# The opening of a two-block transformer kernel in another order: x ahead of the modulation weights, sums and splits moved on three engines

## The chip, the cores and the metric

The program runs on one NeuronCore of a Trainium2 chip. The time is the device time of one execution in microseconds (us). The engines are PE (TensorE), DVE (VectorE), ACT (ScalarE), POOL (GpSimd) and SP (SyncE, which here issues most of the loads). Each engine runs its own instructions in the order in which they are written, and they meet at semaphores.

## What is computed

Two transformer blocks run one after the other on 512 tokens of width 1024. Only the start of the first block bears on this change:

```python
mod = jax.nn.silu(c) @ ada_w[layer] + ada_b[layer]
shift1, scale1, gate1, shift2, scale2, gate2 = [m[:, None, :] for m in jnp.split(mod, 6, axis=-1)]
u = rms_norm(h, norm1_g[layer]) * (1 + scale1) + shift1
z = u @ w_in[layer]
q_a, kc, vc, ksl, vsl, kwn, vwn, g_a, q_b, k_b, v_b, m_a, m_b = jnp.split(z, split_at, axis=-1)
...
```

After it come two kinds of attention over `z`, an MLP, and the second block with its own attention, a gated recurrence and a mixture of 32 experts. All of that is the same in both kernels.

## The kernel before

The function `front` computes everything up to the first block's attention. The order of work is written out by hand, one function for each engine.

**Modulation.** `shift1` and `scale1` have 1024 values each. They are made in four units of 512 values, `units = [(1, 0), (0, 0), (1, 1), (0, 1)]`: unit 0 and unit 2 are the two halves of `scale1`, unit 1 and unit 3 those of `shift1`. A unit needs 2 MB of `ada_w`, loaded by `unit(u)` in two pieces (unit 0) or four (the others). DVE adds it up in `add_up(u)`, which is eight instructions over 128x512, each linked to the one before it: one L780 and seven L782. `add_part(u, j)` is one piece of that. Then PE sums over the partitions in `spread_out(u)` (L1031), and DVE writes the result beside the bias in `to_columns(u)` (L802 for a shift, L804 and L805 for a scale). The biases have come through `cols`, two copies at L1002 and L1003.

**The normed rows.** x lies in `C.h`, four tiles of 128 tokens, loaded by four DMAs. ACT squares and sums each tile (L674), DVE turns the sums into variances (L1000, `ssq`), POOL takes the power, and ACT scales the rows (L679, into `xn`, whose memory the trace calls `sig`). PE transposes them: 16 transposes (L1181) for the first four column blocks, 16 more (L1191) for the last four, and then ACT or DVE applies scale and shift (`take`, L684 and L811) and ACT rounds to the high part (`split`, L692). DVE subtracts to get the low part (`u_low`, L370, output `u_low`).

**The projection.** Products are made of three matmuls of high and low parts (`matmul3`, L377 to L379). The weights `w_in` come in half steps of four row blocks: `weights(i)` loads half i into `raw[i % 2]`, which the trace calls `p_raw`; ACT makes the high part in `w_high_of(i)` (L670, `p_hi`), DVE the low part in `w_low_of(i)` (L370, `p_lo`). PE runs `first_half(0)`, then `spread_out(2)`, the other transposes and `spread_out(3)`, then `first_half(1)` and, from then on, `half(2)`, `half(3)` and so on. `fill` puts a few matmuls without use of their result ahead of both first halves (L145). Half 2 and the later ones are loaded when the buffer is free: half 2 waits for `half_used`, which `first_half(0)` sets.

PE's conditions around the change are these: the transposes wait for `cols_kept`, which DVE sets after the two copies, since both use one PSUM bank; `first_half(0)` waits for `w_low_of(0)` and for `u_low(0)`; `take(0)` waits for `to_columns(0)` and `to_columns(1)`; `spread_out(3)` waits for the sums of unit 3 and for `to_columns(2)`; the second half of `take` waits for `to_columns(3)`.

Of the kernel before, what the change touches and what calls it, by code (L numbers as in the profile page):

```python
# [450 lines left out]
def front(nc, C, M, A, B, s, uT, high, lowT):  # L451
# [31 lines left out]
    with Scope(nc) as s:  # L483
# [27 lines left out]
        rows_in, cols_turned, v_ready, v_copied, v_out = [sem(n) for n in ("rows_in", "cols_turned", "v_ready", "v_copied", "v_out")]  # L511
# [17 lines left out]
        with nc.Block() as block:  # L529
            @block.sync  # L530
            def _(sp):
# [3 lines left out]
                def unit(u):  # L535
                    m, n = units[u]
                    src = eights(ada_w, m * D + 512 * n, 512)
                    for j, (k0, k1) in enumerate(PIECES[u]):
                        sp.dma_start(wbuf[u][:, k0:k1, :], src[:, k0:k1, :]).then_inc(ada_in[u][j], 16)

                def weights(i):
                    first = 0
                    for col, n in w[i // 2][0]:
                        src = w_in[512 * (i % 2):512 * (i % 2) + 512, col:col + n].rearrange("(k p) n -> p k n", p=P)
                        sp.dma_start(raw[i % 2][:, :, first:first + n], src).then_inc(w_landed[i % 2], 16)
                        first += n
                unit(0)
                for j in range(NT):
                    sp.dma_start(C.h[:, j, :], A["x"][0, P * j:P * j + P, :]).then_inc(x_in[j], 16)
                weights(0)  # L550
                unit(1)
                unit(2)
                unit(3)
                weights(1)
                for i, n in enumerate("kv"):
                    sp.wait_ge(summed, 1)
                    for f in range(2):
# [78 lines left out]
            def _(act):  # L636
# [30 lines left out]
                def w_high_of(i):  # L667
                    n = sum(c for _, c in w[i // 2][0])
                    act.wait_ge(w_landed[i % 2], 16 * (i // 2 + 2))
                    nc.scalar.activation(hi[i % 2][:, :, 0:n], raw[i % 2][:, :, 0:n], ACT.Copy).then_inc(w_high, 1)  # L670

                for j in range(NT):
                    act.wait_ge(x_in[j], 16)
                    nc.scalar.activation(xn[:, j, :], C.h[:, j, :], ACT.Square, accum_out=ssq[:, j:j + 1]).then_inc(squares, 1)  # L674
                act.wait_ge(v_out, 32)
                w_high_of(0)
                act.wait_ge(rstd_ready, 1)
                for j in range(NT):
                    nc.scalar.activation(xn[:, j, :], C.h[:, j, :], ACT.Copy, scale=rstd[:, j:j + 1]).then_inc(xn_ready, 1)  # L679

                def take(k):
                    act.wait_ge(turned, k + 1)
# [86 lines left out]
            def _(dve):  # L769
# [19 lines left out]
                def add_up(u):  # L789
                    for j in range(len(PIECES[u])):  # L790
                        add_part(u, j)

                def u_low(k):
                    dve.wait_ge(high_ready, k + 1)
                    low(v, lowT[:, k, :], uT[:, k, :], high[:, k, :]).then_inc(low_dve, 1)

                def to_columns(u):
                    (m, n), c = units[u], slice(4 * units[u][1], 4 * units[u][1] + 4)
                    bias = C.cols1[:, 8 * m + 4 * n:8 * m + 4 * n + 4]
                    dve.wait_ge(spread, u + 1)  # L800
                    if m == 0:
                        v.tensor_tensor(M[0].shift[0][:, c], mod_ps[u][:, 0:4], bias, ALU.add).then_inc(columns, 1)  # L802
                    else:
                        ch.link(v.tensor_tensor(t_[:, :], mod_ps[u][:, 0:4], bias, ALU.add))  # L804
                        v.scalar_tensor_tensor(out=M[0].scale[0][:, c], in0=t_[:, :], scalar=1.0,  # L805
                                               in1=C.cols1[:, 56 + 4 * n:60 + 4 * n], op0=ALU.add, op1=ALU.mult).then_inc(columns, 1)
# [7 lines left out]
                def w_low_of(i):  # L814
                    n = sum(c for _, c in w[i // 2][0])
                    dve.wait_ge(w_high, i + 1)
                    low(v, lo[i % 2][:, :, 0:n], raw[i % 2][:, :, 0:n], hi[i % 2][:, :, 0:n]).then_inc(w_low, 1)
# [177 lines left out]
                v.tensor_scalar(C.tri_neg[:, :], C.later[:, :], -1.0, None, ALU.add)  # L995
                v.tensor_scalar(C.ones_neg[:, :], C.ones[:, :], -1.0, None, ALU.mult)
                v.tensor_scalar(C.ban_turned[:, :], C.later[:, :], -1.0, BIG, ALU.add, ALU.mult)
                add_up(0)
                dve.wait_ge(squares, NT)
                v.tensor_scalar(ssq[:, :], ssq[:, :], 1.0 / D, EPS, ALU.mult, ALU.add).then_inc(var_ready, 1)  # L1000
                dve.wait_ge(cols_turned, 2)
                ch.link(v.tensor_copy(C.cols1[:, :], cols_ps[:, 0:P]))  # L1002
                ch.link(v.tensor_copy(C.cols2[:, :], cols_ps[:, P:2 * P]))  # L1003
                dve.sem_inc(cols_kept, 1)
                to_columns(0)
                add_up(1)
                w_low_of(0)
                to_columns(1)
                for j in range(4):
                    add_part(2, j)  # L1010
                    u_low(j)
                add_up(3)
                w_low_of(1)
                to_columns(2)
                to_columns(3)
                take(4)
# [2665 lines left out]
```

## Time and profile before

| | |
|---|---|
| median of three runs | 1832.65 us (1831.44 to 1833.43) |
| the profiled execution | 1826.66 us, of which the span is 1824.9 us |
| PE busy | 1686.6 us, 92% of the span |
| DVE busy | 771.2 us, 42% |
| ACT busy | 503.1 us, 28% |
| POOL busy | 186.0 us, 10% |
| mean granted TensorE clock | 0.983 |

The profile is of one execution. Times in its rows count from the start of the span. Busy time is a share of the whole span. The opening that the change touches is the first 60 us, about 3% of it. A start time and a duration, both in us, stand at the head of each row of a timeline; the brackets at its end tell how long the engine was idle before it and what ended that. A row merges like instructions that follow one another.

### The profile page before, as it was taken

How to read it: one execution, taken by the hardware profiler on the slowest of the kernel's cores; microseconds unless marked ns; L12 is line 12 of the kernel's file. 1: busy time of each engine (PE TensorE's matmuls, PEld its weight loads, DVE VectorE, ACT ScalarE, POOL GpSimd, SP SyncE). 2: the span in 40 equal slices, each digit the busy share in tenths (PEclk: the TensorE clock that was granted, in tenths of full speed). 3: DMA queues.
4: the chain of work that ended last, by engine and by line, in shares of the span. 5: the costliest groups of instructions: out<-in, count | busy, mean ns of one | idle time of the engine just before them, and what ended most of it. 6: DMA issues, size and time to landing. Idle time of an engine off the chain costs nothing. (4 is left out here: it accounts for less than half of the span.)

```text
span 1824.9 us, 21240 instructions
## 1 busy us (share of the span) xinstructions
PE 1686.6 (92%) x8216; PEld 1143.9 (63%) x8217; DVE 771.2 (42%) x1319; ACT 503.1 (28%) x820; POOL 186.0 (10%) x244
## 2 busy tenths in 40 slices
PE   6999999999999999999999999989899999998772
PEld 4788887766776878878877778777533333333220
DVE  6344324768776677423344555353411111111114
ACT  4322324545313222312234433343111111110001
POOL 1020000000111221200003000002111111110101
PEclk9999999989999999999999999999999999999996
DMA  9424220025534677222221321107999997999995
GB/s 304 113 70 138 70 93 1 1 93 184 187 114 162 231 276 253 71 97 99 100 73 35 93 88 59 62 1 288 421 419 419 420 391 297 420 418 420 419 420 212
DMA packets 114533, 366.31 MB, mean 201 GB/s; under 512 B 21759, under 2 KB 25003, under 8 KB 89843
## 3 DMA queue, kind: packets, MB, share of 16 engines
q1 hardware_dynamic: 107199, 351.25, 51.3%
q0 software_dynamic: 5760, 9.02, 1.4%
q10 hardware_dynamic: 1460, 4.49, 0.6%
q8 instruction: 75, 1.23, 0.3%
q14 instruction: 39, 0.32, 0.1%
HBM read 359.85 MB, written 16.84 MB: 206 GB/s over the span
## 5 line engine op out<-in xcount | busy, mean ns | idle before, releaser
L2380 PE MATMUL x_gpa<-x_ring,x_Ta 128*64 128x512 f32 x608 | 138.0, 605 | 14.3 <-DMA x_ring<-in_w_expert_gate_dram 10.3
L2380 PE MATMUL x_upa<-x_ring,x_Ta 128*64 128x512 f32 x608 | 136.8, 599 | 14.1 <-DMA x_ring<-in_w_expert_up_dram 14.0
L2380 PEld LDWEIGHTS x_gpa<-x_ring,x_Ta 128*64 128x64 f32 x608 | 46.1, 139 | 103.2 <-issue 101.2
L2380 PEld LDWEIGHTS x_upa<-x_ring,x_Ta 128*64 128x64 f32 x608 | 46.1, 138 | 102.4 <-issue 102.4
L370 DVE TENSOR_TENSOR p_lo<-p_raw,p_hi 128x2048 fp32r<-128x2048 f32 (+1 forms) x20 | 44.8, 2238 | 138.9 <-ACT p_hi L670 138.9
L377 PE MATMUL fr_p<-p_hi,u_high 128*128 128x512 f32 x224 | 89.1, 398 | 0.2 <-DVE p_lo L370 0.2
L378 PE MATMUL fr_p<-p_lo,u_high 128*128 128x512 f32 x224 | 88.0, 393 | 0.0
L379 PE MATMUL fr_p<-p_hi,u_low 128*128 128x512 f32 x224 | 88.0, 393 | 0.0
L2442 ACT ACTIVATE x_siga<-x_gpa 128x512 f32<-128x512 f32 x19 | 11.3, 597 | 253.8 <-PE x_gpa L2380 253.8
L2405 PE MATMUL x_y0a<-x_ring,x_aTa 128*64 128x512 f32 x304 | 72.8, 599 | 5.4 <-ACT x_aTa L2447 4.5
L670 ACT ACTIVATE p_hi<-p_raw 128x2048 fp32r<-128x2048 f32 (+1 forms) x20 | 37.5, 1873 | 127.5 <-DMA p_raw<-in_w_in_dram 127.5
L2405 PE MATMUL x_y1a<-x_ring,x_aTa 128*64 128x512 f32 x304 | 71.8, 592 | 0.0
L2432 DVE TENSOR_TENSOR x_siga<-x_siga,x_gpa 128x512 f32<-128x512 f32 x19 | 13.0, 686 | 137.8 <-ACT x_siga L2442 137.8
L2456 DVE TENSOR_TENSOR x_outa<-x_y0a,gates 128x512 f32<-128x512 f32 x19 | 13.1, 691 | 134.6 <-PE x_y1a L2405 134.6
L2435 DVE TENSOR_TENSOR x_acta<-x_siga,x_upa 128x512 f32<-128x512 f32 x19 | 13.1, 687 | 125.3 <-PE x_upa L2380 125.3
L3293 POOL TENSOR_TENSOR hT<-hT 128x512 f32<-128x512 f32 x32 | 47.7, 1491 | 154.4 <-ACT hT L3281 151.4
L2447 ACT ACTIVATE x_aTa<-x_apa 128x512 f32<-128x512 f32 x19 | 11.3, 597 | 169.1 <-PE x_apa L2390 169.1
L370 DVE TENSOR_TENSOR w_lo0o<-w_raw0o,w_hi0o 128x2048 fp32r<-128x2048 f32 x10 | 22.9, 2291 | 80.0 <-ACT w_hi0o L3338 80.0
L377 PE MATMUL mp<-uh,w_hi0m 128*128 128x512 f32 x128 | 51.5, 402 | 3.7 <-DVE w_lo0m L370 2.2
L377 PE MATMUL mp<-uh,w_hi1m 128*128 128x512 f32 x128 | 51.1, 399 | 0.0
L379 PE MATMUL mp<-uh,w_lo0m 128*128 128x512 f32 x128 | 49.9, 390 | 0.0
L378 PE MATMUL mp<-u_low,w_hi0m 128*128 128x512 f32 x128 | 49.9, 390 | 0.0
(828 smaller groups left out, 3939.0 us busy)
## 6 DMA issues: line engine op xcount, KB each, us to landing
x_ring<-in_w_expert_gate_dram SPq DMA_DIRECT2D x64, 1024.0 KB, 25.9
x_ring<-in_w_expert_up_dram SPq DMA_DIRECT2D x64, 1024.0 KB, 27.6
x_ring<-in_w_expert_down_dram SPq DMA_DIRECT2D x64, 1024.0 KB, 26.1
p_raw<-in_w_in_dram SPq DMA_DIRECT2D x18, 1024.0 KB, 5.1
adaw0m<-in_w_ada_dram SPq DMA_DIRECT2D x6, 2048.0 KB, 10.6
adaw1m<-in_w_ada_dram SPq DMA_DIRECT2D x6, 2048.0 KB, 9.3
ada_first<-in_ada_w_dram SPq DMA_DIRECT2D x8, 1024.0 KB, 5.1
w_raw0m<-in_mlp_w_dram SPq DMA_DIRECT2D x8, 1024.0 KB, 7.2
```

The costliest lines, as they stand in the source:

```text
L370: return v.tensor_tensor(out, x, high.bitcast(F32), ALU.subtract)
L377: nc.tensor.matmul(ps, ah, bh, start=start, stop=False)
L378: nc.tensor.matmul(ps, ah, bl, start=False, stop=False)
L379: return nc.tensor.matmul(ps, al, bh, start=False, stop=stop)
L670: nc.scalar.activation(hi[i % 2][:, :, 0:n], raw[i % 2][:, :, 0:n], ACT.Copy).then_inc(w_high, 1)
L2380: mm = nc.tensor.matmul(ps[CAP * f:CAP * f + CAP, :], self.xT[:, k, CAP * f:CAP * f + CAP], w[m + f][k // 4][:, k % 4, :], start=(k == 0), ...
L2405: mm = nc.tensor.matmul(self.yps[n][CAP * f:CAP * f + CAP, :], self.aT[:, k, CAP * f:CAP * f + CAP], w[4 + f][half][:, 2 * (k % 2) + n, :] ...
L2432: ch.link(self.nc.vector.tensor_tensor(self.sig[:, :], self.sig[:, :], self.gps[:, :], ALU.mult))
L2435: ch.link(self.nc.vector.tensor_tensor(self.act[:, :], self.sig[:, :], self.ups[:, :], ALU.mult))
L2442: self.nc.scalar.activation(self.sig[:, :], self.gps[:, :], ACT.Sigmoid).then_inc(self.sig_ready, 1)
L2456: self.nc.vector.tensor_tensor(self.out[:, cols], self.yps[n][:, :], self.M.gate[1][:, cols], ALU.mult).then_inc(self.out_ready[n], 1)
L3293: pool.tensor_tensor(hT[:, b, :], hT[:, b, :], hT[:, b, :], ALU.mult).then_inc(squared, 1)
```

## The change

Three engines get another order. SP loads x first, then units 0 and 1, then both first halves of the weights (`weights(0)`, `weights(1)`), then units 2 and 3. ACT scales the normed rows ahead of `w_high_of(0)`. DVE waits for the squares and writes the variances ahead of `add_up(0)`; the copies of the biases now lie in the middle of unit 1's sums; the low part of block j lies ahead of piece j of unit 2; `w_low_of(1)` lies ahead of `add_up(3)`. No instruction of computing is added or removed, and PE's own order stays.

```diff
--- before.py
+++ after.py
@@ -544,14 +544,14 @@
                         src = w_in[512 * (i % 2):512 * (i % 2) + 512, col:col + n].rearrange("(k p) n -> p k n", p=P)
                         sp.dma_start(raw[i % 2][:, :, first:first + n], src).then_inc(w_landed[i % 2], 16)
                         first += n
-                unit(0)
                 for j in range(NT):
                     sp.dma_start(C.h[:, j, :], A["x"][0, P * j:P * j + P, :]).then_inc(x_in[j], 16)
+                unit(0)
+                unit(1)
                 weights(0)
-                unit(1)
+                weights(1)
                 unit(2)
                 unit(3)
-                weights(1)
                 for i, n in enumerate("kv"):
                     sp.wait_ge(summed, 1)
                     for f in range(2):
@@ -672,11 +672,11 @@
                 for j in range(NT):
                     act.wait_ge(x_in[j], 16)
                     nc.scalar.activation(xn[:, j, :], C.h[:, j, :], ACT.Square, accum_out=ssq[:, j:j + 1]).then_inc(squares, 1)
-                act.wait_ge(v_out, 32)
-                w_high_of(0)
                 act.wait_ge(rstd_ready, 1)
                 for j in range(NT):
                     nc.scalar.activation(xn[:, j, :], C.h[:, j, :], ACT.Copy, scale=rstd[:, j:j + 1]).then_inc(xn_ready, 1)
+                act.wait_ge(v_out, 32)
+                w_high_of(0)
 
                 def take(k):
                     act.wait_ge(turned, k + 1)
@@ -995,22 +995,25 @@
                 v.tensor_scalar(C.tri_neg[:, :], C.later[:, :], -1.0, None, ALU.add)
                 v.tensor_scalar(C.ones_neg[:, :], C.ones[:, :], -1.0, None, ALU.mult)
                 v.tensor_scalar(C.ban_turned[:, :], C.later[:, :], -1.0, BIG, ALU.add, ALU.mult)
-                add_up(0)
                 dve.wait_ge(squares, NT)
                 v.tensor_scalar(ssq[:, :], ssq[:, :], 1.0 / D, EPS, ALU.mult, ALU.add).then_inc(var_ready, 1)
+                add_up(0)
+                for j in range(2):
+                    add_part(1, j)
                 dve.wait_ge(cols_turned, 2)
                 ch.link(v.tensor_copy(C.cols1[:, :], cols_ps[:, 0:P]))
                 ch.link(v.tensor_copy(C.cols2[:, :], cols_ps[:, P:2 * P]))
                 dve.sem_inc(cols_kept, 1)
+                for j in range(2, 4):
+                    add_part(1, j)
                 to_columns(0)
-                add_up(1)
                 w_low_of(0)
                 to_columns(1)
                 for j in range(4):
+                    u_low(j)
                     add_part(2, j)
-                    u_low(j)
+                w_low_of(1)
                 add_up(3)
-                w_low_of(1)
                 to_columns(2)
                 to_columns(3)
                 take(4)
```

On SP the head of the queue, where all loads of the opening are issued, reads so before (`h` is x, `fr_ada_53` to `fr_ada_56` are units 0 to 3, `p_raw` the weight halves):

```order
L533 DMA fr_c<-in_c_dram 128x8 x2
L539 DMA fr_ada_53<-in_ada_w_dram 128x4x512 x2
L549 DMA h<-in_x_dram 128x1024 x4
L545 DMA p_raw<-in_w_in_dram 128x4x256
L545 DMA p_raw<-in_w_in_dram 128x4x128
L539 DMA fr_ada_54<-in_ada_w_dram 128x2x512 x4
L539 DMA fr_ada_55<-in_ada_w_dram 128x2x512 x4
L539 DMA fr_ada_56<-in_ada_w_dram 128x2x512 x4
L545 DMA p_raw<-in_w_in_dram 128x4x256
L545 DMA p_raw<-in_w_in_dram 128x4x128
L558 DMA fr_cw1k<-in_cmp_k_w_dram 64x32x64 x2
L558 DMA fr_cw1v<-in_cmp_v_w_dram 64x32x64 x2
```

and now:

```order
L533 DMA fr_c<-in_c_dram 128x8 x2
L548 DMA h<-in_x_dram 128x1024 x4
L539 DMA fr_ada_53<-in_ada_w_dram 128x4x512 x2
L539 DMA fr_ada_54<-in_ada_w_dram 128x2x512 x4
L545 DMA p_raw<-in_w_in_dram 128x4x256
L545 DMA p_raw<-in_w_in_dram 128x4x128
L545 DMA p_raw<-in_w_in_dram 128x4x256
L545 DMA p_raw<-in_w_in_dram 128x4x128
L539 DMA fr_ada_55<-in_ada_w_dram 128x2x512 x4
L539 DMA fr_ada_56<-in_ada_w_dram 128x2x512 x4
L558 DMA fr_cw1k<-in_cmp_k_w_dram 64x32x64 x2
L558 DMA fr_cw1v<-in_cmp_v_w_dram 64x32x64 x2
```

The loads of x have moved ahead of unit 0, and the second pair of `p_raw` loads from behind units 2 and 3 to ahead of them. What follows `fr_cw1v` is as before.

On DVE the stretch from the last constant to the first low part of u reads so before (`fr_acc` are the sums of a unit, `fr_ssq` the variances, `p_lo_49` the low part of weight half 0):

```order
L997 TENSOR_SCALAR ban_turned<-later 128x128
L780 TENSOR_SCALAR fr_acc<-fr_ada_53,silu_c 128x512
L782 SCALAR_TENSOR_TENSOR fr_acc<-fr_ada_53,silu_c,fr_acc 128x512 x7
L1000 TENSOR_SCALAR fr_ssq<-fr_ssq 128x4
L1002 COPY cols<-fr_p 128x128
L1003 COPY cols<-fr_p 128x128
L804 TENSOR_TENSOR fr_t<-fr_e,cols 128x4
L805 SCALAR_TENSOR_TENSOR scale<-fr_t,cols 128x4
L780 TENSOR_SCALAR fr_acc<-fr_ada_54,silu_c 128x512
L782 SCALAR_TENSOR_TENSOR fr_acc<-fr_ada_54,silu_c,fr_acc 128x512 x7
L370 TENSOR_TENSOR p_lo_49<-p_raw,p_hi 128x4x384
L802 TENSOR_TENSOR shift<-fr_p,cols 128x4
```

and now:

```order
L999 TENSOR_SCALAR fr_ssq<-fr_ssq 128x4
L780 TENSOR_SCALAR fr_acc<-fr_ada_53,silu_c 128x512
L782 SCALAR_TENSOR_TENSOR fr_acc<-fr_ada_53,silu_c,fr_acc 128x512 x7
L780 TENSOR_SCALAR fr_acc<-fr_ada_54,silu_c 128x512
L782 SCALAR_TENSOR_TENSOR fr_acc<-fr_ada_54,silu_c,fr_acc 128x512 x3
L1004 COPY cols<-fr_p 128x128
L1005 COPY cols<-fr_p 128x128
L782 SCALAR_TENSOR_TENSOR fr_acc<-fr_ada_54,silu_c,fr_acc 128x512 x4
L804 TENSOR_TENSOR fr_t<-fr_e,cols 128x4
L805 SCALAR_TENSOR_TENSOR scale<-fr_t,cols 128x4
L370 TENSOR_TENSOR p_lo_49<-p_raw,p_hi 128x4x384
L802 TENSOR_TENSOR shift<-fr_p,cols 128x4
```

The variances have moved from behind the eight instructions on `fr_ada_53` to ahead of them, and the copies into `cols` from ahead of the sums over `fr_ada_54` to their middle.

Further on, the stretch of DVE that holds the sums of units 2 and 3 reads so before (`p_lo_50` is the low part of weight half 1):

```order
L780 TENSOR_SCALAR fr_acc<-fr_ada_55,silu_c 128x512
L782 SCALAR_TENSOR_TENSOR fr_acc<-fr_ada_55,silu_c,fr_acc 128x512
L370 TENSOR_TENSOR u_low<-uT,u_high 128x512
L782 SCALAR_TENSOR_TENSOR fr_acc<-fr_ada_55,silu_c,fr_acc 128x512 x2
L370 TENSOR_TENSOR u_low<-uT,u_high 128x512
L782 SCALAR_TENSOR_TENSOR fr_acc<-fr_ada_55,silu_c,fr_acc 128x512 x2
L370 TENSOR_TENSOR u_low<-uT,u_high 128x512
L782 SCALAR_TENSOR_TENSOR fr_acc<-fr_ada_55,silu_c,fr_acc 128x512 x2
L370 TENSOR_TENSOR u_low<-uT,u_high 128x512
L780 TENSOR_SCALAR fr_acc<-fr_ada_56,silu_c 128x512
L782 SCALAR_TENSOR_TENSOR fr_acc<-fr_ada_56,silu_c,fr_acc 128x512 x7
L370 TENSOR_TENSOR p_lo_50<-p_raw,p_hi 128x4x384
```

and now:

```order
L370 TENSOR_TENSOR u_low<-uT,u_high 128x512
L780 TENSOR_SCALAR fr_acc<-fr_ada_55,silu_c 128x512
L782 SCALAR_TENSOR_TENSOR fr_acc<-fr_ada_55,silu_c,fr_acc 128x512
L370 TENSOR_TENSOR u_low<-uT,u_high 128x512
L782 SCALAR_TENSOR_TENSOR fr_acc<-fr_ada_55,silu_c,fr_acc 128x512 x2
L370 TENSOR_TENSOR u_low<-uT,u_high 128x512
L782 SCALAR_TENSOR_TENSOR fr_acc<-fr_ada_55,silu_c,fr_acc 128x512 x2
L370 TENSOR_TENSOR u_low<-uT,u_high 128x512
L782 SCALAR_TENSOR_TENSOR fr_acc<-fr_ada_55,silu_c,fr_acc 128x512 x2
L370 TENSOR_TENSOR p_lo_50<-p_raw,p_hi 128x4x384
L780 TENSOR_SCALAR fr_acc<-fr_ada_56,silu_c 128x512
L782 SCALAR_TENSOR_TENSOR fr_acc<-fr_ada_56,silu_c,fr_acc 128x512 x7
```

Each `u_low` has moved ahead of its piece of unit 2, and `p_lo_50` ahead of the sums over `fr_ada_56`.

## Rows read from the trace of the kernel before

**Rows 1.** Waits of PE from 59 us on: who waited <- for whom: us, times, longest.

```profile
PE x_upa L2380 <- DMA x_ring<-in_w_expert_up_dram: 14.0, 9, 2.2
...
PE fr_p L377 <- DVE p_lo L370: 0.2, 1, 0.2
```

**Rows 2.** Timeline of DVE, opening: start, us, line, output<-inputs xcount [idle before <-releaser].

```profile
7.38 0.49 DVE L780 TENSOR_SCALAR fr_acc<-fr_ada,silu_c 128x512 f32<-128x512 f32 x1
7.91 5.48 DVE L782 SCALAR_TENSOR_TENSOR fr_acc<-fr_ada,silu_c,fr_acc 128x512 f32<-128x512 f32 x7
17.07 0.17 DVE L1000 TENSOR_SCALAR fr_ssq<-fr_ssq 128x4 f32<-128x4 f32 x1 [3.68 <-ACT sig L674]
17.63 0.29 DVE L1002 COPY cols<-fr_p 128x128 f32<-128x128 f32 x1 [0.39 <-PE fr_p L1174]
...
21.13 4.69 DVE L782 SCALAR_TENSOR_TENSOR fr_acc<-fr_ada,silu_c,fr_acc 128x512 f32<-128x512 f32 x6 [0.15 <-DMA fr_ada<-in_ada_w_dram]
25.74 1.75 DVE L370 TENSOR_TENSOR p_lo<-p_raw,p_hi 128x1536 fp32r<-128x1536 f32 x1
27.78 0.16 DVE L802 TENSOR_TENSOR shift<-fr_p,cols 128x4 f32<-128x4 f32 x1 [0.29 <-PE fr_p L1031]
...
29.58 0.69 DVE L370 TENSOR_TENSOR u_low<-uT,u_high 128x512 fp32r<-128x512 f32 x1 [0.45 <-ACT u_high L692]
...
36.60 0.78 DVE L780 TENSOR_SCALAR fr_acc<-fr_ada,silu_c 128x512 f32<-128x512 f32 x1
...
44.47 0.15 DVE L804 TENSOR_TENSOR fr_t<-fr_e,cols 128x4 f32<-128x4 f32 x1
...
46.03 0.16 DVE L802 TENSOR_TENSOR shift<-fr_e,cols 128x4 f32<-128x4 f32 x1 [1.21 <-PE fr_e L1031]
```

**Rows 3.** Timeline of ACT, opening.

```profile
12.21 0.32 ACTq L645 DMA_DIRECT2D fr_rows<-in_g_mlstm_head_dram  x1
12.58 1.06 ACT L674 ACTIVATE sig<-h 128x1024 f32<-128x1024 f32 x1 [2.88 <-issue]
...
28.04 0.78 ACT L684 ACTIVATE uT<-fr_e,shift,scale 128x512 f32<-128x512 f32 x1 [3.98 <-DVE shift L802]
...
38.18 1.49 ACT L670 ACTIVATE p_hi<-p_raw 128x1536 fp32r<-128x1536 f32 x1 [4.70 <-DMA p_raw<-in_w_in_dram]
...
55.23 1.92 ACT L670 ACTIVATE p_hi<-p_raw 128x2048 fp32r<-128x2048 f32 x1 [5.23 <-DMA p_raw<-in_w_in_dram]
```

**Rows 4.** Timeline of PE, opening.

```profile
21.09 0.66 PE L1181 MATMUL fr_e<-ident,sig 128*128 128x128 f32 x2 [2.00 <-ACT sig L679]
...
24.60 0.63 PE L1181 MATMUL fr_p<-ident,sig 128*128 128x128 f32 x2
25.88 1.87 PE L1031 MATMUL fr_p<-ones,fr_acc 128*128 128x1 f32 x8 [0.64 <-DVE fr_acc L782]
...
31.31 0.80 PE L377 MATMUL fr_p<-u_high,p_hi 128*128 128x512 f32 x1
...
40.07 0.95 PE L1031 MATMUL fr_e<-ones,fr_acc 128*128 128x1 f32 x8
...
41.79 1.04 PE L1191 MATMUL fr_p<-ident,sig 128*128 128x128 f32 x8
44.97 1.02 PE L1031 MATMUL fr_e<-ones,fr_acc 128*128 128x1 f32 x8 [2.14 <-DVE scale L805]
47.16 3.38 PE L145 MATMUL fr_e<-ban,ident 128*128 128x512 f32 x4 [1.17 <-DVE uT L811]
49.56 1.42 PE L377 MATMUL fr_p<-u_high,p_hi 128*128 128x512 f32 x1
...
59.52 0.50 PE L377 MATMUL fr_p<-p_hi,u_high 128*128 128x512 f32 x1 [0.18 <-DVE p_lo L370]
```

**Rows 5.** Stretches ahead of the second half: PE, PEld, DVE, ACT, POOL busy (instructions), granted clock (PEclk), DMA, GB/s.

```profile
47.10:49.50 2.40, 2.34 (x4) 0.98 (x5) 2.00 (x4) 2.36 (x5) 0.00 (x0) 0.60 1.39 168
49.50:51.00 1.50, 1.50 (x4) 0.89 (x3) 1.29 (x2) 0.50 (x1) 0.00 (x0) 0.50 1.15 145
```

## The prediction

> **What bounds the kernel now.** I read the waits of PE first, since PE is busy for 92% of the span. From 59 us on PE waits for loads only in the expert stage, 14.0 us on the up weights being the largest sum, and for DVE's weight split in the front just once, 0.2 us [rows 1]. Those expert loads are themselves issued behind earlier work of PE. So whatever moves the moment at which PE starts `half(2)`, at 59.52 [rows 4], moves the end by the same amount. The question is what sets that moment.
>
> I then read the opening's timelines, DVE first. From 17.07 to 46.03 DVE works almost without a break: the brackets in these rows add up to small gaps, 0.39, 0.15, 0.29, 0.45 and 1.21 [rows 2]. Its sums of the modulation units are what PE and ACT wait for: PE is idle for 2.14 ahead of `spread_out(3)` at 44.97 and for 1.17 ahead of the fill at 47.16, both on DVE [rows 4], and ACT starts `take(0)` at 28.04 after 3.98 of waiting for `to_columns(1)` [rows 3]. Ahead of 17.07 DVE has time: it does `add_up(0)` from 7.38 to 13.39 and then waits 3.68 for ACT's squares [rows 2]. That is the one wide gap, and unit 0 is summed in front of it at no cost.
>
> Loads come close second: weight half 2 has landed by 55.23 [rows 3], and its split ends in the 0.18 for which PE waits at 59.52 [rows 4]. So this path lies only 0.2 us behind PE's own.
>
> **Part 1: variances ahead of `add_up(0)`.** DVE now stands at the wait for the squares from about 7.3 on, with all sums queued behind it. When do the squares come? ACT issues its small loads until 12.53 and starts the first square at 12.58, its idle time put down to issue and not to x [rows 3]. Before, the fourth square could start by 15.9 at the latest, since DVE had all four at 17.07 [rows 2], a square and its sum taking 1.1 to 1.2; so x and unit 0 together, the first 4 MB of the queue, had landed by 15.9. With x first it lands earlier than that, but ACT's issues still hold the first square at 12.58. Four squares at about 1.05 end at 16.8 instead of 17.0, and I take 0.1 to 0.3 for the gain. So `add_up(0)`, 6.0 us long (7.38 to 7.91 + 5.48), begins at about 17.1 instead of 7.38. Unit 0 is now the second of the same 4 MB and lands by 15.9, before it is wanted. The whole 6.0 us falls into the stretch in which DVE has no gaps.
>
> **Part 2: the way to the first low part.** From 17.1: `add_up(0)` to 23.1, half of unit 1 (one of 0.5 and three of 0.78, the 0.78 being 4.69 over six [rows 2]) to 25.9, two copies to 26.6, the other half to 29.7, `to_columns(0)` to 30.1, weight split 0, 1.75, to 31.8. The copies and columns waited before (0.39 and about as much again) and don't now, which is where part of the 6.0 comes back. But PE transposes only once the copies are done, at 26.6. Its 16 transposes took from 21.09 to 25.2, 4.1 us, then paced by ACT about as much as by PE [rows 4]. I take 4.0, to 30.7, and 1.9 for `spread_out(1)` (25.88 to 27.75), to 32.6. Thus `to_columns(1)` comes at 32.7 against 27.78: 4.9 later. Bounds: if PE does the transposes and the sums at the speed of the later rows (eight in 1.04 at 41.79, four sums in 1.02), `to_columns(1)` follows DVE's own 31.8, so 4.0; if something adds to the 32.7, at most the half us of a wait between engines, so 5.4. ACT's scaled rows, which now come 1.4 earlier, are ready by 22.6 and gain nothing, since the transposes wait for the copies.
>
> **Part 3: low parts ahead of unit 2's pieces.** `u_low(0)` still comes 1.80 behind `to_columns(1)` (27.78 to 29.58), as ACT must take and split first. Before, piece 0 of unit 2 (0.5 + 0.78, 1.3 us) ran in that wait; now it stands behind. So 1.3 us more of DVE's work lies on the path, and the 1.8 is idle. The later low parts hide ACT as before: ACT needs some 1.4 per block, DVE 2.2.
>
> **Part 4: weight split 1 ahead of `add_up(3)`.** From `u_low(0)` to the end of both it was 14.9 us (29.58 to 44.47) and is the same 14.9 in the other order. Half 1 of the weights lands earlier than its 38.18 of before [rows 3], since it is loaded ahead of units 2 and 3, and is wanted at 42.8. PE wants its split only at 49.56, so having it early gives nothing. The columns of unit 2 come as late as before after it.
>
> **Part 5: the loads.** SP's queue holds the same bytes up to the compression weights. Unit 3 now lands last of them, at about the 38.2 at which half 1 did, and is wanted at about 44.5. Half 2 of the weights waits for `first_half(0)`: PE starts that at about 36.3, 8.8 long, so it ends at 45.1; SP reached this load at about 44.5. Its landing moves from 55.2 by 0.6 at most, and PE is late by far more. No cost as long as parts 1 to 3 cost over 1 us.
>
> **Sum.** 4.9 (unit 0 in the full stretch, less the gaps closed) + 1.3 (piece 0 uncovered) = 6.2 later for `to_columns(2)`, 50.7 instead of 44.47, and so for `to_columns(3)`, 52.2 instead of 46.03, and for `first_half(1)`, 55.8 instead of 49.56. PE has done its second transposes by 47.8 (42.8 before plus 5.0), so it waits longer, not less. At `half(2)` the 0.2 of waiting for its weight split goes, which leaves +6.0. The profiled execution took 1826.66, its span 1824.9 and 1.8 around it; it becomes 1832.7. The median of the three runs, 1832.65, lies 6.0 above that one execution by chance of the run, so against it I forecast 1838.7.
>
> **What the clock may add.** Ahead of the second half PE ran at a granted clock of 0.60 and then 0.50, which is 1.2 GHz, until 51.0, after 2.14 and 1.17 of idling [rows 4, 5]. Now the first idle stretch is 47.8 to 51.2, 3.4 us. If the clock is down for all of fill, `spread_out(3)` (1.87 as at 25.88 instead of 1.02) and some 3 us of `first_half(1)`, this adds up to 2.9; if it never falls, some 1.4 is saved (0.7 of the fill, 0.7 of the 1.5 us at 0.50). I take nothing. The Trainium skill, "TensorE: Matmul & The Clock Gate", section "Why this matters for your kernels", says that gaps between bursts of matmuls bring the clock down, so it speaks for the upper side; by it alone the sum would be nearer +8 to +9. By that rule the trace agrees, with 0.60 and 0.50 behind two short waits.
>
> **Rivals.** A change within 0.2%, 3.7 us, can't be told from none.
>
> *The clock falls longer* (10%): +8.9, 1841.5, worked out above. For it speaks the longer idling, against it that the clock was down before too.
>
> *The clock stays up* (9%): +4.0 to +4.6, with the transposes at full speed (+4.0 instead of +4.9) about +3.7; I give 1836.8.
>
> *The squares come early* (6%): if ACT's 2.88 of idling at 12.58 were a wait for x after all, the squares could end by about 12, and `add_up(0)` would run when unit 0 lands, from 12.4. Saves 4.6: +1.4, 1834.1. Against it stands the row of ACT's last issue, 12.21 + 0.32, right ahead of the first square [rows 3].
>
> *The loads set `half(2)`, not DVE* (6%, the other side, not slower): if DVE's path had slack, the start of `half(2)` would be the landing at 55.23 and the splits behind it, the same bytes as before, and what is won ahead of it could not exceed the 0.2 of waiting. 1832.5. It would decide if `first_half(1)` could start by 49.9, that is if `to_columns(3)` came by 46.3. DVE's rows leave no room for that, unless the 6.0 of unit 0 found a gap of its size.
>
> **How the numbers follow.** The forecast has 69%, with its own bounds of +4.9 to +7.4 (parts 1 and 2: -0.9 and +0.5; the clock, in part: -0.5 and +1). Slower by over 0.2%: the forecast, the long fall and most of the third, 84%. Same: the squares, most of the loads and a part of the third, 12%. Faster, from a draw of runs or a cause that I don't see: 4%. The range leaves out the loads and squares at the lower end and only what exceeds the upper clock case: 1834.5 to 1842.0.
>
> **What would show it.** In the profile after: DVE idle from about 7.3 to 16.9, the first L780 at about 17.1; PE's L1181 from about 26.7 and no wait for ACT between; `u_low(0)` at about 34.5; L1031 for unit 3 at about 51.2; the first L377 of the second half at 55 to 57; the first of `half(2)` at 65 to 66 without a wait for `p_lo`; from there on PE's rows shifted as they are. Wrong it would be if L780 began before 14, or if the second half began by 52, or if the later stages took back the shift.

## The result, and the profile after

The changed kernel is slower: 1839.87 us median of 13 runs (1834.87 to 1844.90) against 1832.65 (1830.80 to 1838.41), a ratio of 1.0033 with a 95% interval from 1.0022 to 1.0044, which is 4.0 to 8.1 us. The ratio is the recorded one and not the quotient of the two medians, which lie 7.2 us apart. A second set of 12 runs later gave 1838.69 and a ratio of 1.0029 (1.0012 to 1.0045). The profiled execution took 1837.99, its span 1836.2.

The page shows the same 8216 matmuls as before and the same work on DVE. PE is busy for 1693.5 us in place of 1686.6, at a mean granted clock of 0.978 in place of 0.983 in these two executions:

```profile
span 1836.2 us, 21240 instructions
PE 1693.5 (92%) x8216; PEld 1150.4 (63%) x8217; DVE 771.2 (42%) x1319; ACT 503.0 (27%) x820; POOL 184.7 (10%) x244
```

DVE is busy for 771.2 us as before. These are its rows in the opening of the changed kernel (start, us, line, output<-inputs, and in brackets the idle time ahead and its releaser), to be read against [rows 2]:

```profile
16.82 0.17 DVE L999 TENSOR_SCALAR fr_ssq<-fr_ssq 128x4 f32<-128x4 f32 x1 [9.56 <-ACT sig L674]
...
17.42 5.48 DVE L782 SCALAR_TENSOR_TENSOR fr_acc<-fr_ada,silu_c,fr_acc 128x512 f32<-128x512 f32 x7
22.81 0.48 DVE L780 TENSOR_SCALAR fr_acc<-fr_ada,silu_c 128x512 f32<-128x512 f32 x1
...
25.69 0.29 DVE L1004 COPY cols<-fr_p 128x128 f32<-128x128 f32 x1
...
31.64 0.16 DVE L802 TENSOR_TENSOR shift<-fr_p,cols 128x4 f32<-128x4 f32 x1
33.37 0.69 DVE L370 TENSOR_TENSOR u_low<-uT,u_high 128x512 fp32r<-128x512 f32 x1 [1.57 <-ACT u_high L692]
...
49.52 0.15 DVE L804 TENSOR_TENSOR fr_t<-fr_e,cols 128x4 f32<-128x4 f32 x1
...
51.07 0.16 DVE L802 TENSOR_TENSOR shift<-fr_e,cols 128x4 f32<-128x4 f32 x1 [1.21 <-PE fr_e L1034]
```

DVE's one gap has grown from 3.68 to 9.56 us, and the sums of unit 0, which stood ahead of it, stand behind it. ACT's row says why the gap does not end sooner: its first square still follows its own issues, 12.53 against 12.58 in [rows 3], though x was loaded first.

```profile
12.53 1.06 ACT L674 ACTIVATE sig<-h 128x1024 f32<-128x1024 f32 x1 [2.87 <-issue]
...
31.90 0.78 ACT L684 ACTIVATE uT<-fr_e,shift,scale 128x512 f32<-128x512 f32 x1 [6.63 <-DVE shift L802]
```

PE's rows, to be read against [rows 4]: the first transposes, the sums of units 1 and 3, the fill and the first product of the second half, and the first product of `half(2)`:

```profile
26.46 0.66 PE L1184 MATMUL fr_e<-ident,sig 128*128 128x128 f32 x2 [1.64 <-issue]
...
29.47 0.64 PE L1184 MATMUL fr_p<-ident,sig 128*128 128x128 f32 x2
29.90 1.71 PE L1034 MATMUL fr_p<-ones,fr_acc 128*128 128x1 f32 x8
...
50.01 1.02 PE L1034 MATMUL fr_e<-ones,fr_acc 128*128 128x1 f32 x8 [3.23 <-DVE scale L805]
52.21 3.39 PE L145 MATMUL fr_e<-ban,ident 128*128 128x512 f32 x4 [1.17 <-DVE uT L811]
55.00 0.82 PE L377 MATMUL fr_p<-u_high,p_hi 128*128 128x512 f32 x1
...
64.05 0.50 PE L377 MATMUL fr_p<-p_hi,u_high 128*128 128x512 f32 x1
```

PE waits 3.23 us for the sums of unit 3, where it waited 2.14, and `half(2)` starts at 64.05, 4.5 us later than at 59.52, with no wait for its weight split. The waits of PE behind that point are nearly those of before; the largest, of [rows 1], is now:

```profile
PE x_upa L2383 <- DMA x_ring<-in_w_expert_up_dram: 13.9, 9, 2.0
```

### The profile page after: what moved, and what is told of

The parts are those of the page before. It is cut to its first block and busy times, and to the rows that moved or that the text cites. A ratio compares the mean times of both kernels' runs of the same rounds, so it can differ in the third digit from the quotient of the medians.

```text
span 1836.2 us, 21240 instructions
## 1 busy us (share of the span) xinstructions
PE 1693.5 (92%) x8216; PEld 1150.4 (63%) x8217; DVE 771.2 (42%) x1319; ACT 503.0 (27%) x820; POOL 184.7 (10%) x244
## 5 line engine op out<-in xcount | busy, mean ns | idle before, releaser
L2445 ACT ACTIVATE x_siga<-x_gpa 128x512 f32<-128x512 f32 x19 | 11.3, 597 | 254.1 <-PE x_gpa L2383 254.1
L2450 ACT ACTIVATE x_aTa<-x_apa 128x512 f32<-128x512 f32 x19 | 11.3, 597 | 169.0 <-PE x_apa L2393 169.0
L379 PE MATMUL mp<-uh,w_lo0m 128*128 128x512 f32 x128 | 51.2, 400 | 0.0
```

The costliest lines, as they stand in the source:

```text
L379: return nc.tensor.matmul(ps, al, bh, start=False, stop=stop)
L2445: self.nc.scalar.activation(self.sig[:, :], self.gps[:, :], ACT.Sigmoid).then_inc(self.sig_ready, 1)
```

## The experiments

The theory under test: DVE's serial work from 17 us on sets the start of `half(2)`, and the change puts 6 us of sums and one uncovered piece into it. The rivals: the order of the loads makes the loss; and steps behind 60 us belong to the change. ACT's first square starts between 12.53 and 13.11 in all profiles. The landmarks read in each, with the ratio of the times to those of the kernel before on the same chip, are these:

| kernel | `to_columns(1)` | `to_columns(3)` | `half(2)` | median us | ratio (95%) |
|---|---|---|---|---|---|
| before | 27.78 | 46.03 | 59.52 | 1832.65 | |
| before, second profile | 27.64 | 45.87 | 60.31 | 1833.20 | 1.0007 (0.9996 to 1.0018) |
| changed | 31.64 | 51.07 | 64.05 | 1839.87 | 1.0033 (1.0022 to 1.0044) |
| changed, second profile | 31.68 | 51.50 | 65.34 | 1838.69 | 1.0029 (1.0012 to 1.0045) |
| before, sums late | 33.68 | 51.92 | 66.24 | 1840.09 | 1.0024 (1.0011 to 1.0036) |
| before, lows first | 28.23 | 50.63 | 65.18 | 1837.23 | 1.0016 (1.0004 to 1.0028) |
| changed, sums early | 27.64 | 47.16 | 61.33 | 1834.42 | 0.9998 (0.9982 to 1.0014) |
| changed, lows back | 31.67 | 49.90 | 64.40 | 1835.70 | 1.0010 (0.9997 to 1.0023) |
| before, loads only | 31.97 | 51.02 | 64.03 | 1835.94 | 1.0015 (1.0004 to 1.0027) |
| changed, rows back | 31.55 | 51.78 | 65.21 | 1837.74 | 1.0031 (1.0016 to 1.0047) |
| changed, gap filled | 32.04 | 53.23 | 66.41 | 1838.66 | 1.0036 (1.0022 to 1.0049) |
| filled version | 27.57 | 45.48 | 58.77 | 1832.09 | 0.9996 (0.9985 to 1.0008) |

The first two columns are DVE's rows L802 (L806 in the filled version) and are exact to some tenths. The third holds PE's clock as well, of which more below. Each ratio is to the runs of the kernel before that belong to the same set, whose medians were 1833.89 for the first four variants made, 1832.69 and 1832.82 for the later ones, so the medians of the table can't be set against 1832.65 directly. The times scatter more than most of the effects: single runs of one kernel lie up to 10 us apart and more. For sums late, lows first, lows back and loads only the ratios give 1 to 3 us less than the shift of `half(2)`, for the changed kernel 0.3 to 1.5 more. The intervals are 4 to 6 us wide, so the landmarks carry the argument, and the times agree with them only roughly.

**Sums late.** The kernel before with one edit:

```diff
-                add_up(0)
                 dve.wait_ge(squares, NT)
                 v.tensor_scalar(ssq[:, :], ssq[:, :], 1.0 / D, EPS, ALU.mult, ALU.add).then_inc(var_ready, 1)
+                add_up(0)
```

> The kernel before with one edit: add_up(0) behind the wait for the squares and the variances; loads, ACT and the low parts as before. Chain theory (DVE's serial work from 17 us on sets the start of half(2)): add_up(0) runs 17.1 to 23.1, to_columns(1) comes at 33.1 instead of 27.78, and half(2) starts at 64 to 65 instead of 59.52, so this one edit makes the whole +4.5 us of the changed kernel, or more. Rival (the new order of the loads makes the loss): half(2) stays within 0.5 us of 59.52.

DVE's rows of this kernel, the start of the sums and the two shifts:

```profile
17.50 0.48 DVE L780 TENSOR_SCALAR fr_acc<-fr_ada,silu_c 128x512 f32<-128x512 f32 x1
...
33.68 0.16 DVE L802 TENSOR_TENSOR shift<-fr_p,cols 128x4 f32<-128x4 f32 x1 [0.29 <-PE fr_p L1031]
...
51.92 0.16 DVE L802 TENSOR_TENSOR shift<-fr_e,cols 128x4 f32<-128x4 f32 x1 [1.21 <-PE fr_e L1031]
```

The loads are those of before, and `to_columns(1)` is 5.9 us late, 0.6 more than expected, of which 0.4 is a later start of the squares in this execution; `half(2)` at 66.24 lies over the 64 to 65 of the expectation. So this edit alone makes a loss of the size of the whole change; nothing else of the change is needed for it. The changed kernel is earlier, 31.64, because it starts the sums of unit 1 right behind those of unit 0 (22.81), while here they stand behind `to_columns(0)`, which waits for PE (25.73).

**Lows first.** The kernel before with this edit:

```diff
                 for j in range(4):
-                    add_part(2, j)
                     u_low(j)
+                    add_part(2, j)
-                add_up(3)
                 w_low_of(1)
+                add_up(3)
```

> The kernel before with the low part of block j ahead of piece j of unit 2 and weight split 1 ahead of add_up(3), nothing else. Chain theory: the first piece of unit 2, 1.3 us, loses its cover, so to_columns(2) is 1.3 late (45.8) and half(2) starts at 60.6, +1.1. Rival (low parts early let PE start first_half(0) earlier, and that pays): half(2) at 59.5 or earlier.

The rows of ACT and of DVE that matter, one fence for each view:

```profile
39.16 1.49 ACT L670 ACTIVATE p_hi<-p_raw 128x1536 fp32r<-128x1536 f32 x1 [5.24 <-DMA p_raw<-in_w_in_dram]
```

```profile
28.23 0.16 DVE L802 TENSOR_TENSOR shift<-fr_p,cols 128x4 f32<-128x4 f32 x1 [0.29 <-PE fr_p L1031]
...
40.67 1.76 DVE L370 TENSOR_TENSOR p_lo<-p_raw,p_hi 128x1536 fp32r<-128x1536 f32 x1 [2.31 <-ACT p_hi L670]
...
50.63 0.16 DVE L802 TENSOR_TENSOR shift<-fr_e,cols 128x4 f32<-128x4 f32 x1 [2.02 <-PE fr_e L1031]
```

The expectation missed: `to_columns(3)` is 4.6 us late instead of 1.3, and `half(2)` comes at 65.18 instead of 60.6. It priced the uncovered piece and forgot the load: in the queue order of before, weight half 1 comes last, ACT has its high part only at 40.65, and DVE, with all of unit 3's sums behind the split, stands for 2.31. PE's sums of unit 3 ran at half pace on top (2.02 of waiting in place of 1.21). 28.23 is 0.45 late by the start of this execution. Of the 4.15 that are left, 1.3 + 2.3 + 0.8 = 4.4 are more than enough, small waits of before having gone. The granted clock was at 0.50 for 10.2 us here, from 47.7 on. So this part of the change is bearable only together with the earlier load of half 1.

**Lows back.** The changed kernel with that same edit undone.

> The changed kernel with the low parts and weight split 1 in the order of before. Chain theory: to_columns(2) 1.3 earlier than in the changed kernel (48.3), half(2) at 62.8, +3.3. Rival (low parts early pay): half(2) later than 64.

`to_columns(3)` comes at 49.90 instead of 51.07 and 51.50, so 1.2 to 1.6 earlier, as expected for one piece of sums of 1.3 us. `half(2)` was expected at 62.8 and came at 64.40, between the two profiles of the changed kernel: this execution had 6.8 us of low clock at the start of the second half, as the second profile of the changed kernel had, against whose 65.34 it is 0.9 earlier. The ratio, 1.0010, is lower than 1.0033 by more than 1.2 us would make it, but the intervals touch.

**Sums early.** The changed kernel with `add_up(0)` back ahead of the wait for the squares.

> The changed kernel with add_up(0) back ahead of the wait for the squares; x is still loaded first. Chain theory: unit 0 now lands in two pieces at about 13 and 15.5, so add_up(0) ends at about 19 and not at 13.4; half(2) starts at about 61, +1.5, so most of the 4.5 us comes back and what stays is the uncovered piece. Rival (loads): half(2) stays at 64.

```profile
12.59 0.49 DVE L780 TENSOR_SCALAR fr_acc<-fr_ada,silu_c 128x512 f32<-128x512 f32 x1 [5.33 <-DMA fr_ada<-in_ada_w_dram]
...
27.64 0.15 DVE L802 TENSOR_TENSOR shift<-fr_p,cols 128x4 f32<-128x4 f32 x1
...
47.16 0.16 DVE L802 TENSOR_TENSOR shift<-fr_e,cols 128x4 f32<-128x4 f32 x1 [1.31 <-PE fr_e L1034]
```

One call moved, and `to_columns(1)` is back at its place of before, 27.64, although unit 0 lands at 12.6. Of the 5.0 us at `to_columns(3)` 1.1 stays, the uncovered piece, and `half(2)` comes at 61.33 where 61 was expected. The ratio to before is 0.9998. With sums late this settles the cause of the shift in the opening: of the change's parts, as they stand together, the wait for the squares ahead of unit 0's sums is the one that costs, and the uncovered piece adds about 1 us.

**Loads only.** The kernel before with the changed kernel's order of loads.

> The kernel before with the new order of loads alone (x, units 0 and 1, both weight halves, units 2 and 3). Chain theory: unit 0 lands at 12.6 and later, add_up(0) ends at 19 instead of 13.4, and ACT, which still makes weight split 0 ahead of the normed rows, gets that half only at 23.8, so the rows are ready at 29.5 and to_columns(1) comes at 31.6; to_columns(3) at 49.9, half(2) at 63.4 (+3.9). Rival (the early x pays back): half(2) at 60 or earlier.

```profile
12.99 0.49 DVE L780 TENSOR_SCALAR fr_acc<-fr_ada,silu_c 128x512 f32<-128x512 f32 x1 [5.74 <-DMA fr_ada<-in_ada_w_dram]
...
27.54 1.75 DVE L370 TENSOR_TENSOR p_lo<-p_raw,p_hi 128x1536 fp32r<-128x1536 f32 x1
31.97 0.16 DVE L802 TENSOR_TENSOR shift<-fr_p,cols 128x4 f32<-128x4 f32 x1 [2.68 <-PE fr_p L1031]
```

```profile
24.17 1.48 ACT L670 ACTIVATE p_hi<-p_raw 128x1536 fp32r<-128x1536 f32 x1 [6.80 <-DMA p_raw<-in_w_in_dram]
25.56 4.26 ACT L679 ACTIVATE sig<-h,fr_rstd 128x1024 f32<-128x1024 f32 x4
```

`to_columns(1)` came at 31.97, `to_columns(3)` at 51.02 where 49.9 was expected; the difference is 0.4 of start and 0.8 of PE's sums at half pace. `half(2)` at 64.03 is 0.6 over the expectation. By itself the new order of loads costs nearly as much at this landmark as the late sums, and in two parts. The first piece of unit 0 is there at 12.99 and not at about 7.5, so DVE's own chain ends at 29.3, 1.65 later than the 27.64 of the kernel before in its second profile. Then DVE waits 2.68 more for PE, whose transposes wait for the normed rows: ACT stands for 6.80 us at a weight half that now lands behind units 0 and 1, with the rows queued behind it. In the changed kernel the rows go first and this second part is gone; the first is hidden there, since the sums of unit 0 start only at 16.90.

**Rows back.** The changed kernel with ACT's order of before.

> The changed kernel with ACT's order of before (weight split 0 ahead of the normed rows). Chain theory: the weight half lands at about 23.8, so the rows are scaled from 25.3 to 29.5 and PE's first transposes end at 29.9 instead of 29.7; to_columns(1) stays within 0.5 us of 31.7 and to_columns(3) of 51.1: the early rows are worth nothing where the transposes wait for the copies. Rival (early rows pay): to_columns(3) later by 2 us or more.

`to_columns(1)` at 31.55, against 31.64 and 31.68: no difference. `to_columns(3)` at 51.78 is 0.7 over 51.07, a little more than the half us that was allowed for: PE's sums of unit 3 ran at half pace in this execution (1.84 us in place of 1.02). The early rows are worth nothing where DVE is late anyway. Where it is not, they matter: in loads only, which has not got them, DVE waits those 2.68 us. Sums early, which has them, is at 27.64 against the 31.97 of loads only, but it has other parts of the change as well. The edits are not a sum of prices.

**The two kernels once more.** For the drift behind 60 us.

> The kernel before itself, for a second profile of it. If the steps of 1.7 us by which the two profiles drift apart behind 60 us (a shift of 4.5 at 60 us, 11.3 at the end) are drops of the granted clock that fall anywhere, this profile shows them at other places than the first, its span some us over 1824.9, and half(2) again at 59.4 to 60.2. If they belong to the change, it repeats the first to within 1 us all along.

> The changed kernel itself, for a second profile and more times. Chain theory: to_columns(3) 5.0 to 5.2 us behind that of the kernel before (50.9 to 51.5); half(2) at 64 to 66, since in nine profiles the granted clock was at 0.50 for 3.4 or for 6.9 us at the start of the second half, and the first profile had the shorter one. If the steps of 1.7 us behind 60 us belong to the change, its shift to the kernel before at the end is again near 11; if they fall anywhere, it lies near 5 to 7 on the mean.

Between the first two profiles the shift is 4.5 us at `half(2)`, 5.0 around 500 us, 8.1 at 950, and 11.3 at the end. Between the second two it is 5.0 at `half(2)`, 5.0 around 500, 4.2 at 950 and 7.6 at the end. So the shift of the opening is carried on through the kernel, and in the second pair nothing is added before 950. The granted clock shows the steps. Three stretches of the first profile of the changed kernel (PE, PEld, DVE, ACT and POOL busy, granted clock, DMA, GB/s):

```profile
95.00:100.00 5.00, 5.00 (x32) 4.08 (x29) 2.34 (x5) 0.71 (x3) 0.00 (x0) 0.66 0.01 3
...
685.00:695.00 10.00, 10.00 (x45) 8.17 (x44) 9.50 (x11) 1.91 (x1) 3.65 (x3) 0.83 0.37 126
715.00:725.00 10.00, 10.00 (x45) 8.43 (x46) 9.08 (x12) 1.91 (x1) 0.00 (x0) 0.83 0.67 239
```

In the first profile of the kernel before, one stretch in which its second profile has no drop, and then two that answer to the last two above:

```profile
375.00:390.00 15.00, 13.59 (x32) 7.22 (x32) 6.04 (x12) 5.96 (x8) 0.00 (x0) 0.66 0.41 140
680.00:690.00 10.00, 10.00 (x52) 8.31 (x51) 9.57 (x11) 1.92 (x1) 3.64 (x3) 1.00 0.38 125
710.00:720.00 10.00, 10.00 (x46) 8.36 (x47) 9.50 (x13) 1.92 (x1) 0.00 (x0) 1.00 0.62 210
```

The second profile of the kernel before has these:

```profile
375.00:390.00 15.00, 13.59 (x54) 7.79 (x54) 8.60 (x16) 8.49 (x13) 0.00 (x0) 1.00 0.40 140
420.00:430.00 10.00, 10.00 (x43) 7.33 (x42) 8.44 (x15) 4.08 (x7) 0.00 (x0) 0.83 0.35 115
```

A row with 0.83 over 10 us, or 0.66 over 5, is a drop that takes 1.7 us; 0.66 over 15 us takes 5.1. The second profile of the kernel before has drops near 685 and 712 that the first has not, and one of 1.7 near 422 in place of the 5.1 near 380. So many places catch a drop in some executions and not in others, in both kernels; behind the opening and ahead of the last 40 us the profiles have 7 to 13 of them each. The first pair's shift, taken between the same matmul in both profiles, follows them: it falls from 6.5 us at 370 to 1.8 at 395, behind the 5.1 near 380, and grows from 6.5 to 8.1 between 700 and 720.

Whether the changed kernel has more of them isn't shown. Its two profiles have 13 and 12, those of the kernel before 7 and 9, but the filled version, which is no slower than before, has 13 too. Over many runs the mean granted clock was 0.9788 (25 runs of the changed kernel) against 0.9793 to 0.9797 (three sets of 23 to 31 runs of the kernel before), which is a difference of 1 to 2 us over the span and no more than the scatter allows. So most of the 6.8 us by which the first pair of profiles drifted apart behind 60 us is no part of the change: the ratio puts 6 on the whole, the landmarks 4.5 to 5.0, and the difference lies within the interval.

**Gap filled.** The changed kernel with this edit on PE:

```diff
                 spread_out(2)
+                pe.wait_ge(out_act, 1)
+                fill(nc, C, E0, 6)
                 for k in range(4, KD):
```

> The changed kernel with six matmuls of fill ahead of the second transposes, so that PE idles about 1 us instead of 3.2 ahead of spread_out(3); they end before DVE's sums, so they cost nothing on the chain. If idling brings the clock down there, it now stays up: the fill and the first products of the second half run at 0.43 and 0.23 apiece, and half(2) starts 12.5 to 13 us behind to_columns(3) in place of 13.0 to 14.5. If the clock falls regardless, the distance stays in 13.0 to 14.5.

```profile
45.26 5.40 PE L145 MATMUL fr_e<-ban,ident 128*128 128x512 f32 x12
...
52.24 0.95 PE L1034 MATMUL fr_e<-ones,fr_acc 128*128 128x1 f32 x8
...
54.37 2.67 PE L145 MATMUL fr_e<-ban,ident 128*128 128x512 f32 x4 [1.17 <-DVE uT L811]
56.05 1.42 PE L377 MATMUL fr_p<-u_high,p_hi 128*128 128x512 f32 x1
```

```profile
46.00:55.50 9.50, 8.33 (x38) 5.12 (x37) 6.20 (x12) 1.93 (x4) 0.82 (x4) 1.00 0.85 164
55.50:58.90 3.40, 3.40 (x7) 2.00 (x7) 2.10 (x4) 3.40 (x4) 0.00 (x0) 0.50 0.00 0
```

The experiment was badly sized: six calls of fill are twelve passes, 5.4 us and not 2.6, so PE was itself late and `to_columns(3)` moved to 53.23. For the clock it still says something. PE was busy without a break to 53.2 and idle for only 1.17 ahead of the last fill, and the clock fell all the same, for 3.4 us from 55.5, while PE was busy again. The distance from `to_columns(3)` to `half(2)` was 13.2, at the lower end of the other profiles (13.0 to 14.6), and not the 12.5 to 13 of a clock that stays up. So closing the first gap did not keep the clock up in this one execution; whether closing the second would was not tried.

**The filled version**, meant to beat both: on the kernel before, the loads in the order unit 0, x, unit 1, both weight halves, units 2 and 3, with weight half 2 ahead of the second compression weight; normed rows first on ACT; and on DVE:

```diff
                 to_columns(0)
                 add_up(1)
-                w_low_of(0)
                 to_columns(1)
+                w_low_of(0)
                 for j in range(4):
-                    add_part(2, j)
                     u_low(j)
+                    add_part(2, j)
                 add_up(3)
-                w_low_of(1)
                 to_columns(2)
+                w_low_of(1)
                 to_columns(3)
```

> A version meant to beat both: unit 0 first and then x, unit 1, both weight halves, units 2 and 3; normed rows ahead of weight split 0; add_up(0) in DVE's early gap; to_columns(1) ahead of weight split 0, which then hides ACT's first take and split; weight split 1 between the columns of units 2 and 3; the load of weight half 2 ahead of the second compression weight. Chain theory: to_columns(1) at 25.8, to_columns(3) at 45.0, half(2) at 58.4 instead of 59.5, so 1 us faster, which the times alone will hardly tell. Rival (weight half 2's landing holds half(2) whatever its place in the queue): 59.5.

```profile
27.57 0.16 DVE L806 TENSOR_TENSOR shift<-fr_p,cols 128x4 f32<-128x4 f32 x1 [1.96 <-PE fr_p L1035]
...
45.48 0.15 DVE L806 TENSOR_TENSOR shift<-fr_e,cols 128x4 f32<-128x4 f32 x1
...
51.27 2.29 DVE L370 TENSOR_TENSOR p_lo<-p_raw,p_hi 128x2048 fp32r<-128x2048 f32 x1 [1.02 <-ACT p_hi L674]
```

`half(2)` starts at 58.77, 0.8 to 1.5 us ahead of the kernel before, and its split is ready at 53.6 instead of 59.5, so the loads no longer stand beside DVE's path. The ratio is 0.9996, from 0.9985 to 1.0008: its interval lies wholly under that of the changed kernel, but the 1 us to the kernel before can't be told by the times. `to_columns(1)` came 1.8 later than expected: the sums of unit 1 stand behind `to_columns(0)` and begin at 19.62, where I had let them begin as soon as the unit landed. The rival, that the landing of weight half 2 holds `half(2)` at 59.5 whatever its place in the queue, is out, though by less than 1 us: the profile at 58.77 had the short spell of low clock (3.4 us), as the first profile of the kernel before had, and against that one the gain is 0.75.

## Why the prediction was right, point by point

The cause that the forecast named held, and its range held the time. The ratio is worth +6.0 us, the difference of the medians 7.2, where +6.0 was said. That the ratio hits it to a tenth is luck, as the sum below shows. Of the landmarks, the sums began at 16.90 where 17.1 was said, the transposes at 26.46 where it was 26.7, `u_low(0)` came at 33.37 and not at 34.5, the sums of unit 3 on PE at 50.01 and not at 51.2, and `half(2)` at 64.05 (65.34 in the second profile) where 65 to 66 was said.

- *Part 1, sums behind the squares.* Right. DVE stood from 7.3 to 16.82, ACT's issues and not x set the first square, and moving this one call back or forth moves the whole loss (sums late, sums early).
- *Part 2, the way to the first low part.* The mechanism was right, the size off: +3.9 instead of +4.9. The term that was mis-sized is PE's. The 16 transposes took 3.4 us (26.46 to 29.90) where I took 4.0, since they were no longer paced by ACT, and the sums of unit 1 1.7 instead of 1.9. With that PE finished by 31.6, level with DVE's own split 0 at 31.5, which is the lower bound that the prediction gave and did not take. The row used, 4.1 us for the transposes, had ACT's pace in it. DVE's own account gives the same 3.9, and shows two gaps of before that the prediction left out of its list:

```profile
19.13 0.16 DVE L804 TENSOR_TENSOR fr_t<-fr_e,cols 128x4 f32<-128x4 f32 x1 [0.88 <-PE fr_e L1031]
...
19.70 0.49 DVE L780 TENSOR_SCALAR fr_acc<-fr_ada,silu_c 128x512 f32<-128x512 f32 x1 [0.21 <-DMA fr_ada<-in_ada_w_dram]
```

With 0.39, 0.15 and 0.29 they make 1.9 us of gaps ahead of `to_columns(1)`, all of which are gone; 6.0, less 1.9, less the 0.25 by which the variances come earlier (17.07 to 16.82), is 3.85.
- *Part 3, the uncovered piece.* Right: 1.3 expected, 1.57 of waiting at `u_low(0)` seen, and 1.2 to 1.6 come back with the old order.
- *Part 4, weight split 1.* Right for the changed kernel, where it was ready long before. What the prediction said only in passing, that half 1 lands earlier, is a condition: without it the same edit costs 2.3 us more (lows first).
- *Part 5, the loads.* Right that they cost nothing here. The split of weight half 2 started at 56.88, and was done by 59.2, almost 5 us ahead of need.
- *The sum.* 5.0 and 5.6 at `to_columns(3)` in the two pairs of profiles where 6.2 was said, and 4.5 and 5.0 at `half(2)` where 6.0 was said; the two profiles of each pair are alike in the length of the low clock there. The total came out at the forecast because the remaining 1 us, which is less than the interval of either set, was on the same side. No run tells whether it is scatter or a little more time at low clock.
- *The clock.* The rival cases had too simple a picture, idling longer, falling longer; the profiles show such a tendency and no more. The clock was at 0.50 for 3.4 us in four of the twelve profiles, for 6.8 in seven and for 10.2 in one (lows first). Where PE had waited 3.9 us or more ahead of the sums of unit 3 it was never the short spell (second profile of the changed kernel, sums early and rows back with 4.6, lows first with 4.0). With 3.2 it was 6.8 three times (second profile of the kernel before, lows back, loads only) and 3.4 once, in the first profile of the changed kernel. With 2.2 or less it was 3.4 three times (first profile of the kernel before, filled version, gap filled) and 6.8 once (sums late). Even the kernel before waits for 2.14 in one profile and 3.24 in the other, so the length can't be told ahead for one execution. Three of these spells, for the changed kernel, the kernel before in its second profile, and lows first:

```profile
51.65:55.05 3.40, 2.84 (x5) 1.30 (x5) 2.99 (x5) 3.32 (x7) 0.00 (x0) 0.50 0.47 169
```

```profile
46.20:53.00 6.80, 5.99 (x10) 3.47 (x11) 4.04 (x6) 3.56 (x6) 0.00 (x0) 0.50 1.14 220
```

```profile
47.85:57.95 10.10, 8.03 (x19) 5.36 (x20) 5.47 (x11) 5.54 (x7) 0.82 (x4) 0.50 0.59 130
```

The rule of the Trainium skill that the prediction weighed ("TensorE: Matmul & The Clock Gate", section "Why this matters for your kernels") agrees with the traces in that the clock fell behind gaps in every profile. But the page speaks of longer gaps than those of gap filled (1.17 us), the filled version (1.54) and sums late (1.21 and 1.17), behind which it fell as well; and near 690 and 717 the rows above show drops with PE busy for all of 10 us. There the measurement decides. The +8 to +9 did not come: even the changed kernel's profile with the longer spell against that of the kernel before with the shorter one makes 5.8 at `half(2)`.

## What to carry to other kernels

A wait placed ahead of work that does not need it moves that work behind the wait; on an engine that is later busy without a break, the whole length of the work is lost, here 6 us less what small gaps give back. Ask of each reordering what the engine did in the gap that it had. And parts of a reordering can each cost as much as the whole (loads only +5.0, lows first +4.6, sums late +5.9, all together +5.0 at the same landmark), so they have to be judged in the order of all queues together.

## What was not expected of the hardware

The granted clock of the changed kernel reads 1.00 up to 36 us, but PE's pace there is not always the full one. The same six passes of fill take 4.37 us in the changed kernel and 2.82 with sums early:

```profile
31.00:36.00 5.00, 5.00 (x11) 2.62 (x12) 3.22 (x7) 4.00 (x7) 0.00 (x0) 1.00 1.05 380
```

```profile
31.47 4.37 PE L145 MATMUL fr_p<-ban,ident 128*128 128x512 f32 x6
```

```profile
26.95 2.82 PE L145 MATMUL fr_p<-ban,ident 128*128 128x512 f32 x6
```

In the one PE is still coming up to full pace, in the other it has. That is a difference between executions and not between kernels: these passes took 4.27 us in the first profile of the kernel before and 2.82 in its second, and 2.82 too in the second of the changed kernel. In an opening, then, the pace has to be read from the spacing of the instructions and not from the clock column. The other surprise is how much of the scatter of this kernel, 10 us between runs, seems to come in steps of 1.7 us, now and then two or three at once, at places that recur from profile to profile. Of 31 runs of the kernel before, the fastest (1829.33) had a mean granted clock of 0.983 and the slowest (1839.04) one of 0.976. So two single profiles can't be compared by their spans, only by landmarks ahead of the first such step.
